# Delta-rule scan in pairs of heads, and the first projection product ahead of the last tile's turn

### What does this kernel compute?

```python
def gated_delta_chunked(q, k, v, g, beta):
...
    u, w = sol[..., :dv], sol[..., dv:]
...
    def step(state, inp):
        u_n, w_n, qd_n, qk_n, ku_n, d_n = inp
        v_new = u_n - jnp.einsum('bhcd,bhdv->bhcv', w_n, state)
        o_n = jnp.einsum('bhcd,bhdv->bhcv', qd_n, state) + jnp.einsum('bhij,bhjv->bhiv', qk_n, v_new)
        state = d_n[..., None, None] * state + jnp.einsum('bhcd,bhcv->bhdv', ku_n, v_new)
        return state, o_n
...
def mix_gla_gdn(h, w_in, gla_w2, gla_b, gla_norm, conv_w, a_log, dt_bias, gdn_norm, w_out):
...
    ob = rms_norm(from_chunks(ob), gdn_norm) * jax.nn.silu(zb.reshape(bsz, s, GDN_HEADS, GDN_DV).astype(f32))
    o = jnp.concatenate([oa.reshape(bsz, s, GLA_V), ob.reshape(bsz, s, GDN_V)], axis=-1).astype(h.dtype)
    return o @ w_out
```

### Which lines change?

The scan's steps are done for heads 0 and 1 (bank 4) and heads 2 and 3 (bank 5) by themselves, each with semaphore steps of its own. TensorE issues `up` right behind `ws`, and the next tile's transposes and the turn of the output behind `up`. The intra-chunk output goes to bank 0 for every tile, and the turned output to bank 1, which it shares with the inter-chunk product. `mod_sums` for layer 0 uses three banks and not four; its second pair of rows moves behind the scan. The projection's banks are numbered from another start, its job (0, 0) is issued ahead of the last tile's `turn_output_b`, and TensorE waits for named steps there instead of for the barrier; the other engines keep the barrier. In GLA's preparation one `tensor_tensor` becomes a `scalar_tensor_tensor` with the factor 1.0.

```diff
@@ -291,11 +291,11 @@
...
         GDP_DVE = Steps(sem("gdn_prep_dve"), ["kb", "vb"])
-        GDN_DVE = Steps(sem("gdn_dve"), ["vn0", "s0", "vn1", "s1"])
+        GDN_DVE = Steps(sem("gdn_dve"), [f"{n}{c}{g}" for c in range(2) for n in ("vn", "s") for g in "ab"])
         GDH_DVE = Steps(sem("gdn_norm_dve"), ["osum", "var", "n1", "n2", "n3", "rstd", "on"])
...
         GDO_ACT = Steps(sem("gdn_out_act"), ["oT"])
-        GDN_PE = Steps(sem("gdn_pe"), ["ws0", "up0", "ws1", "up1", "o"])
+        GDN_PE = Steps(sem("gdn_pe"), [f"{n}{c}{g}" for c in range(2) for n in ("ws", "up") for g in "ab"] + ["o"])
         GDO_PE = Steps(sem("gdn_out_pe"), ["oT"])
@@ -508,7 +508,7 @@
...
         sums = ring[:, 0].rearrange("p k f -> p (k f)")[:, 0:2 * D]
-        MOD_BANKS = [(2, 3, 6, 7), (0, 1, 2, 3)]
+        MOD_BANKS = [(3, 6, 7), (0, 1, 2, 3)]
 
@@ -632,7 +632,12 @@
...
         LOGIT_BANK = 3
-        O_BANKS = (0, 5)
+
+        def out_bank(t, n):
+            return (2 * t + n + 2) % 3
+
+        O_BANK, INTER_BANK = 0, 1
+        PAIR_BANKS = (("a", 4, 0), ("b", 5, 2))
         GATE_BANK, UP_BANK, TURN_BANK, Y_BANK, X_BANK = 3, 0, 1, 4, 6
@@ -1251,8 +1256,11 @@
...
                 pe.wait_ge(GDH_DVE.sem, GDH_DVE.at(t, "on"))
+                pe.wait_ge(GDN_ACT.sem, GDN_ACT.at(min(t + 1, TT - 1), "oi"))
+                if t == TT - 1:
+                    pe.wait_ge(GDO_ACT.sem, GDO_ACT.at(t - 1, "oT"))
                 for hd in range(HEADS):
-                    ins = turn(bank(O_BANKS[t % 2])[:, cols(hd)], on_b[:, hd])
+                    ins = turn(bank(INTER_BANK)[:, cols(hd)], on_b[:, hd])
                 ins.then_inc(GDO_PE.sem, GDO_PE.one("oT"))
@@ -1263,13 +1271,14 @@
...
                     pe.wait_ge(GDN_ACT.sem, GDN_ACT.at(t - 1, "oi"))
+                    pe.wait_ge(GDH_DVE.sem, GDH_DVE.at(t - 1, "osum"))
                 for hd in range(HEADS):
                     for r in halves():
-                        mm(bank(O_BANKS[t % 2])[r, cols(hd)], qkt[r, HEADS * t + hd], vn[r, hd], start=True, stop=True)
+                        mm(bank(O_BANK)[r, cols(hd)], qkt[r, HEADS * t + hd], vn[r, hd], start=True, stop=True)
                 for hd in range(HEADS):
...
                         at_ = 3 + P * t + CHUNK * c
-                        ins = mm(bank(1)[r, cols(hd)], qkvT[:, hd, at_:at_ + CHUNK], st_b[:, (2 * t + c) % 3, hd], start=True, stop=True)
+                        ins = mm(bank(INTER_BANK)[r, cols(hd)], qkvT[:, hd, at_:at_ + CHUNK], st_b[:, (2 * t + c) % 3, hd], start=True, stop=True)
                 ins.then_inc(GDN_PE.sem, GDN_PE.one("o"))
@@ -1277,28 +1286,29 @@
...
                 for c, r in enumerate(halves()):
-                    if c:
-                        pe.wait_ge(GDN_DVE.sem, GDN_DVE.at(t, "s0"))
-                    elif t:
-                        pe.wait_ge(GDN_DVE.sem, GDN_DVE.at(t - 1, "s1"))
-                    for hd in range(HEADS):
-                        ins = mm(bank(4)[r, cols(hd)], wt_b[:, b, c, hd], st_b[:, (2 * t + c) % 3, hd], start=True, stop=True)
-                    ins.then_inc(GDN_PE.sem, GDN_PE.one(f"ws{c}"))
+                    for g, bk, h0 in PAIR_BANKS:
+                        if c:
+                            pe.wait_ge(GDN_DVE.sem, GDN_DVE.at(t, f"s0{g}"))
+                        elif t:
+                            pe.wait_ge(GDN_DVE.sem, GDN_DVE.at(t - 1, f"s1{g}"))
+                        for hd in (h0, h0 + 1):
+                            ins = mm(bank(bk)[r, cols(hd - h0)], wt_b[:, b, c, hd], st_b[:, (2 * t + c) % 3, hd], start=True, stop=True)
+                        ins.then_inc(GDN_PE.sem, GDN_PE.one(f"ws{c}{g}"))
+                    for g, bk, h0 in PAIR_BANKS:
+                        pe.wait_ge(GDN_DVE.sem, GDN_DVE.at(t, f"vn{c}{g}"))
+                        if c == 0:
+                            pe.wait_ge(GDP_ACT.sem, GDP_ACT.at(t, "ku"))
+                        for hd in (h0, h0 + 1):
+                            ins = mm(bank(bk)[:, cols(hd - h0)], ku_b[r, b, hd], vn[r, hd], start=True, stop=True)
+                        ins.then_inc(GDN_PE.sem, GDN_PE.one(f"up{c}{g}"))
                     if c == 0 and ahead:
...
                         turn_output_b(t - 2)
-                    if not ahead:
-                        if c == 0:
-                            pe.wait_ge(GDP_ACT.sem, GDP_ACT.at(t, "u"))
-                            pe.wait_ge(sums_in, 16)
-                        mod_sums(0, 2 * c, 2 * c + 2)
-                    pe.wait_ge(GDN_DVE.sem, GDN_DVE.at(t, f"vn{c}"))
-                    if c == 0:
-                        pe.wait_ge(GDP_ACT.sem, GDP_ACT.at(t, "ku"))
-                    for hd in range(HEADS):
-                        ins = mm(bank(4)[:, cols(hd)], ku_b[r, b, hd], vn[r, hd], start=True, stop=True)
-                    ins.then_inc(GDN_PE.sem, GDN_PE.one(f"up{c}"))
+                    if c == 0 and not ahead:
+                        pe.wait_ge(GDP_ACT.sem, GDP_ACT.at(t, "u"))
+                        pe.wait_ge(sums_in, 16)
+                        mod_sums(0, 0, 2)
                 if ahead:
@@ -1325,18 +1335,22 @@
...
 
+            def project_job(l, t, n):
+                c, j = first[("abo", 0) if l == 0 else ("swo", 1)] + n, 8 * l + 2 * t + n
+                if t == 0:
+                    pe.wait_ge(chunk_in[c % RING], loaded(c))
+                if 2 * t + n >= 3:
+                    pe.wait_ge(outp_dve.sem, outp_dve.at(j - 3, "tmp"))
+                for k in range(KD):
+                    ins = mm(bank(out_bank(t, n)), oT[:, k, cols(t)], slot(c)[:, k], start=(k == 0), stop=(k == 7))
+                ins.then_inc(outp_pe.sem, outp_pe.one("job"))
+
             def project_out(l):
-                c0 = first[("abo", 0) if l == 0 else ("swo", 1)]
+                j = 8 * l + 7
                 for t in range(TT):
                     for n in range(2):
-                        j = 8 * l + 2 * t + n
-                        if t == 0:
-                            pe.wait_ge(chunk_in[(c0 + n) % RING], loaded(c0 + n))
-                        if 2 * t + n >= 3:
-                            pe.wait_ge(outp_dve.sem, outp_dve.at(j - 3, "tmp"))
-                        for k in range(KD):
-                            ins = mm(bank((2 * t + n) % 3), oT[:, k, cols(t)], slot(c0 + n)[:, k], start=(k == 0), stop=(k == 7))
-                        ins.then_inc(outp_pe.sem, outp_pe.one("job"))
+                        if l or t or n:
+                            project_job(l, t, n)
                     if t:
@@ -1594,11 +1608,17 @@
...
                 gdn(t)
+            mod_sums(0, 2, 4)
             turn_output_b(TT - 2)
             mod_sums(0, 4, 8)
+            pe.wait_ge(GLN_ACT.sem, GLN_ACT.at(0, "oT3"))
+            pe.wait_ge(GDO_ACT.sem, GDO_ACT.at(0, "oT"))
+            project_job(0, 0, 0)
             turn_output_b(TT - 1)
-            nc.tensor.drain().then_inc(phase_done, 1)
-            pe.wait_ge(phase_done, 3 * 3)
+            pe.sem_inc(phase_done, 1)
+            pe.wait_ge(GDH_DVE.sem, GDH_DVE.at(TT - 1, "osum"))
+            pe.wait_ge(GDO_ACT.sem, GDO_ACT.at(TT - 1, "oT"))
+            pe.wait_ge(MOD_ACT[0].sem, MOD_ACT[0].at(0, "r7"))
             project_out(0)
...
@@ -1855,12 +1875,12 @@
...
                 act.wait_ge(GDO_PE.sem, GDO_PE.at(t, "oT"))
-                f(oT[:, HEADS:2 * HEADS, cols(t)], bank(O_BANKS[t % 2], HEADS, P)).then_inc(GDO_ACT.sem, GDO_ACT.one("oT"))
+                f(oT[:, HEADS:2 * HEADS, cols(t)], bank(INTER_BANK, HEADS, P)).then_inc(GDO_ACT.sem, GDO_ACT.one("oT"))
 
...
                 act.wait_ge(GDN_PE.sem, GDN_PE.at(t, "o"))
-                by_head(oi_b, bank(1), pexp[:, 5, t]).then_inc(GDN_ACT.sem, GDN_ACT.one("oi"))
+                by_head(oi_b, bank(INTER_BANK), pexp[:, 5, t]).then_inc(GDN_ACT.sem, GDN_ACT.one("oi"))
 
@@ -1876,19 +1896,17 @@
...
                     gdn_inter(t - 1)
-                    if t >= 2:
-                        put_output_b(t - 2)
                     gdn_squares(t - 1)
+                if t >= 2:
+                    put_output_b(t - 2)
                 if ahead:
                     gdn_k_rows(t + 1)
-                else:
-                    put_mod(0, 0, 2)
                 if t:
...
                 else:
-                    put_mod(0, 2, 4)
+                    put_mod(0, 0, 2)
 
@@ -2075,8 +2093,9 @@
...
             gdn_inter(TT - 1)
+            put_mod(0, 2, 4)
+            gdn_squares(TT - 1)
             put_output_b(TT - 2)
-            gdn_squares(TT - 1)
             gdn_root(TT - 1)
@@ -2348,7 +2367,8 @@
...
                     r = slice(CHUNK * c, CHUNK * c + CHUNK)
-                    ins = v.tensor_tensor(ku[r, t % 2, c], pqk[r, t, 256:512], ekb_all[r, t], ALU.mult)
+                    ins = v.scalar_tensor_tensor(out=ku[r, t % 2, c], in0=pqk[r, t, 256:512], scalar=1.0, in1=ekb_all[r, t],
+                                                 op0=ALU.mult, op1=ALU.mult)
```

(19 more changed lines are left out.)

### Where does the old version spend its time?

The page is one execution under the profiler, slowest core; times in us unless marked ns, Lnnn a source line. Parts: engine busy times, 40 slices in busy tenths (PEclk is TensorE's granted clock), DMA queues, the critical chain, the costliest instruction groups (busy, mean ns, idle before and its releaser), DMA issues. The chain is left out here.

```text
span 1445.5 us, 16580 instructions
## 1 busy us (share of the span) xinstructions
PE 1247.7 (86%) x6560; PEld 947.2 (66%) x6560; DVE 1058.6 (73%) x1240; ACT 695.8 (48%) x901; POOL 326.0 (23%) x134
## 2 busy tenths in 40 slices
PE   4897994777889869999999949967897799999992
PEld 4676883557754558888888744435446688888882
DVE  4477986756344649999999946868266499999994
ACT  6222433031231317777777623128422477777770
POOL 2000000400000012565565200000000054654441
PEclk8899997888689879999999969988996899999997
DMA  9788355016212548999999365453016599999955
GB/s 329 247 281 313 121 166 197 15 45 236 88 57 89 199 169 325 379 393 376 374 380 377 141 243 178 148 208 126 0 44 247 186 365 374 379 385 389 378 202 193
DMA packets 63828, 337.52 MB, mean 234 GB/s; under 512 B 11933, under 2 KB 12446, under 8 KB 49668
## 3 DMA queue, kind: packets, MB, share of 16 engines
q1 hardware_dynamic: 52212, 313.68, 58.2%
q0 software_dynamic: 11392, 22.39, 4.4%
q10 hardware_dynamic: 144, 0.35, 0.1%
HBM read 324.92 MB, written 28.84 MB: 245 GB/s over the span
## 5 line engine op out<-in xcount | busy, mean ns | idle before, releaser
L1473 PE MATMUL ps<-ring_r,work_r 128*128 128x512 f32 x536 | 212.4, 396 | 0.0
L2524 DVE TENSOR_TENSOR ring_r<-ring,early_mod_r 128x2048 fp32r<-128x2048 f32 x76 | 188.9, 2516 | 27.1 <-ACT early_mod_r L1626 26.7
L1471 PE MATMUL ps<-early_mod_r,work_r 128*128 128x512 f32 x468 | 186.9, 399 | 9.3 <-DVE work_r L2827 4.7
L1626 ACT ACTIVATE work<-ps 128x512 f32<-128x512 f32 (+3 forms) x121 | 80.3, 671 | 232.2 <-PE ps L1473 133.7
L1472 PE MATMUL ps<-early_mod_r,work_r 128*128 128x512 f32 x468 | 183.3, 392 | 0.0
L864 POOL TENSOR_TENSOR work<-work,early_mod 128x1024 f32<-128x1024 f32 x30 | 146.1, 4871 | 152.4 <-ACT work L1626 152.4
L1626 ACT ACTIVATE work_r<-ring 128x2048 fp32r<-128x2048 f32 (+2 forms) x83 | 129.6, 1582 | 64.8 <-PE ps L990 64.8
L981 PE MATMUL ps<-const,work 128*128 128x128 f32 (+1 forms) x696 | 105.3, 295 | 52.8 <-ACT work L1626 23.9
L1626 ACT ACTIVATE early_mod_r<-ring 128x2048 fp32r<-128x2048 f32 x79 | 147.5, 1909 | 0.3 <-PE ps L1473 0.2
L1471 PE MATMUL ps<-work_r 128*128 128x512 f32 x324 | 132.1, 408 | 7.6 <-DVE work_r L2827 4.7
L981 PEld LDWEIGHTS ps<-const,work 128*128 128x128 f32 (+1 forms) x696 | 89.5, 153 | 74.9 <-issue 25.9
(11 more groups left out here) (326 smaller groups left out, 2341.7 us busy)
## 6 DMA issues: line engine op xcount, KB each, us to landing
ring<-in_moe_w_up_dram SPq DMA_DIRECT2D x33, 2048.0 KB, 10.7
early_mod<-in_ada_w_dram SPq DMA_DIRECT2D x80, 512.0 KB, 4.6
ring<-in_moe_w_gate_dram SPq DMA_DIRECT2D x19, 2048.0 KB, 9.6
hT<-in_moe_w_down_dram SPq DMA_DIRECT2D x16, 2048.0 KB, 9.9
ring<-in_moe_w_down_dram SPq DMA_DIRECT2D x15, 2048.0 KB, 10.2
work<-in_moe_w_gate_dram SPq DMA_DIRECT2D x14, 2048.0 KB, 10.5
ring<-in_ab_w_in_dram SPq DMA_DIRECT2D x6, 2048.0 KB, 9.9
ring<-in_ada_w_dram SPq DMA_DIRECT2D x8, 1024.0 KB, 14.3
```

What stands on the lines that cost most here:

```text
L1471: mm(out, a_lo, w_hi, start=first_, stop=False)
L1473: return mm(out, a_hi, w_lo, start=False, stop=last_)
L1626: return nc.scalar.activation(out, in_, fn, **kw)
L2524: v.tensor_tensor(half_of(l, m, half, True), half_of(l, m, half), highs[(2 * m + half) % MHIGHS].bitcast(F32), ALU.subtract).then_inc(SV.s ...
```

### How fast was the old version?

| | us |
|---|---|
| median of 3 runs | 1436.57 |
| lowest and highest | 1431.82, 1445.03 |
| the profiled execution, its own time | 1447.54 |
| the profiled execution, its span | 1445.5 |
| TensorE matmul busy in it | 1247.7 (86%) |
| VectorE busy | 1058.6 (73%) |
| ScalarE busy | 695.8 (48%) |

### What was expected?

The prediction took a serial chain between TensorE and VectorE as the bound where the change acts; 5 (scan) + 1.5 (last tile) + 1.5 (projection's start) = 8 us saved, giving 1428.5 us, range 1419 to 1438.

### Did it help?

The edit saved 1.1% of the run time.

| | before | after |
|---|---|---|
| median of 20 runs, us | 1441.12 | 1424.16 |
| lowest and highest, us | 1431.82, 1450.97 | 1417.80, 1434.71 |
| span of the profiled execution, us | 1445.5 | 1421.1 |
| its mean granted TensorE clock | 0.909 | 0.917 |

The ratio is 0.9887 with a 95% interval of 0.9866 to 0.9908: 16.3 us faster (1441.12 x 0.0113), between 13 and 19. The time before is the median of 20 runs here; the first three gave 1436.57.

What follows compares the result with a forecast made beforehand.

Steps and rivals of the forecast that it cites:

- a serial chain between TensorE and VectorE: In the scan: this chain, not either engine's work, bounds the kernel; second-half products start 4.80 us after the first's (tile 2).
- the four tiles' sum: Scan, tiles 0 to 3: 0.6 us less per first half and 0.7 per second half, 5 us in all.
- the term of its own: Last tile: two sums of 1.99 us leave the space between W·S and the second half's update, 1.5 us more saved.
- The scan's term: Scan with pairs of heads: first half 4.2 us, 0.6 less; second half 0.7 less by overlap; 5 us over four tiles.
- The hand-over: From the last output product to the projection: job 0 at 5.6 us, job 1 at 13.9 to 15.8, 1.5 us saved.
- The wait for ScalarE: Before the projection: with one bank fewer the last sum waits for ScalarE, so job 0 was put at 5.6 us.
- The strongest counter-argument: Pairs double the hand-overs: 16 extra at 0.3 us each, no overlap, first job again at 8.9 us, giving 1442 us.
- The changed multiply in GLA's preparation: In GLA's preparation: the changed multiply was taken as costing or saving nothing.

Runs made afterwards that it cites:

- the hand-over alone: Kernel before with only the projection's start changed (job (0, 0) before the last turn, named waits, three banks for layer 0's sums): 1436.45 us against 1440.70, ratio 0.9985.

### Why the prediction came out as it did

**The outcome.** The prediction was 1428.5 us, 8 below the 1436.57 measured by then. Measured were 1424.16, 16.3 us (13 to 19) below before: inside the range, in the forecast direction, and about double the gain. Faster by over 1% had been given a chance of 0.14, and that is what came out (1.13%, interval 0.92 to 1.34). That the measured time lies only 4.3 us from the forecast is in part luck: before was put at 1436.57 from three runs and came out at 1441.12 over twenty, and this 4.6 us covers half of the gain that was missed.

**The main cause.** The gain lies in the scan: with the changed scan and the old barrier the kernel took 1424.75 us, 15.6 below before and as much as with the whole change. In the two traces the scan fell from 57.5 to 39.2 us, from two sources. One is TensorE's clock: in the old scan it stood at 1.2 GHz through tile 0 and for about half of tiles 1 and 2 (granted clock 0.50, 0.75, 0.77), with TensorE waiting 2.07 us for VectorE in each of them; with the waits nearly gone it rose within tile 0 and stayed at 2.4 GHz. With nothing changed but spare transposes put into those waits, the chain as it was, tile 2 fell from 14.54 to 11.48 us and the scan by 10.7 us to 46.8, and the kernel got faster by 5.5 us (1.0 to 9.8). The other 7.6 us of the traces, down to 39.2, are the shorter chain. Which of the two is the larger is not settled: by these traces it is the clock, by the timed runs the spare transposes give 5.5 of the 16.3 us. An estimate from both: 16.3 less the chain's 7.6 and the 2.1 at the projection's start leaves 6.6 us for the clock.

**The chain was read rightly.** The prediction saw a serial chain between TensorE and VectorE and gave its shortening 5 us over four tiles and 1.5 more in the last one, 6.5 in all. The step from the filled old scan to the new one, both at 2.4 GHz from the end of tile 0, is 7.6. Tile 2's first half fell by 1.08 us, not 0.6, as 0.14 us of waiting for the subtraction was left where half a microsecond was reckoned; the second half, up to the solve, fell by 0.63, forecast 0.7. The last tile, at 2.4 GHz in both traces, fell from 9.66 to 6.89: 2.8 us, of which 1.3 were in the four tiles' sum and 1.5 in the term of its own. Not all of that is saved: two sums, 1.8 us of TensorE's time, moved from this tile to behind the scan.

**The step that failed.** The scan's term was 0.6 us for each tile's first half and 0.7 for its second, and of what follows it says only that "the solve behind it starts that much sooner". That takes the clock of the old trace as given and puts the shorter chain on top; a rise of the clock had no term. But the clock moved with the idle time which the change removed. The solve and the output products behind the second half, with the last records of the update, took 6.78 us in tile 2 before, and 4.03 with the spare transposes in the waits and the order as it was; in the changed kernel they took 3.86. In whole tiles, the old scan with the spare transposes was shorter by 4.24, 3.35 and 3.06 us in tiles 0, 1 and 2, together the 10.7 us. The evidence was in the trace of before, though in none of the rows that the prediction lists: 16 records with an output of 64x128 took 1.97 us in tile 2, and equal ones 1.09 in the last tile. The Trainium skill, in "TensorE: Matmul & The Clock Gate", section "A second HAM failure mode: psum-queue depth-cycling", says that a TensorE which idles briefly and often between groups of matmuls can swing between its two clocks. The old scan's trace agrees: waits of 0.85 and 1.22 us in every tile went with 0.75 and 0.77 of the full clock in tiles 1 and 2. Other traces agree less: with all four heads at once and the transposes behind the update, TensorE waited 0.85 us twice a tile and kept 2.4 GHz.

**The hand-over had the right size for another reason.** The prediction put job 0 of the projection at 5.6 us behind the last output product, job 1 at 13.9 to 15.8, and 1.5 us saved. The traces show 5.8, 14.0 and 2.1 saved. The wait for ScalarE that the prediction saw there is not in the changed kernel's trace: the two sums that moved behind the scan fill that place. And most of the 2.1 is the clock in job 0, which VectorE could read 8.94 us after its start in the old trace, at 0.81 of the full clock; with the changed scan and the old barrier it was 7.24 us, at the full clock, and in one trace of the old scan and the old barrier, with a few spare transposes, 7.24 as well. With the changed scan and the old barrier job 0 was through 15.0 us behind the last output product, so the early start by itself is 1.0 us. With the hand-over alone the kernel took 1436.45 us against 1440.70, a ratio of 0.9985 (0.9954 to 1.0016); with the new scan and the old barrier it took 1424.75, as much as with both. Its worth was not measurable.

**The strongest counter-argument did not come.** It was that the pairs double the hand-overs between the engines, 16 more at 0.3 us each, for 1442 us in all (1436.57 and 4.8 make 1441.4). No run shows such a price: the waits for VectorE that were left in the scan are at most 0.22 us each, and tiles 1 and 2 got shorter in every part. The changed multiply in GLA's preparation was taken as nothing: its eight instructions lasted 0.42 to 4.63 us each before and after alike.

**Which part of the change does it.** Without the pairs but with the new order the scan took 44.2 us (1432.37 us in all, 9.8 below before); with the pairs but the old order 39.7 us (1427.58, 13.1 below). In its trace either one kept the clock at 2.4 GHz from tile 1 on. At that clock, tiles 1 and 2 together took 22.5 us with the old chain (and the spare transposes in its waits), 22.1 with the new order alone, 20.2 with the pairs alone and 19.5 with both: the pairs bring most of the shorter chain.

**What stays open.** The traces show 20.4 us less for the changed part, the timed runs 16.3, and the filled old scan shows 10.7 against 5.5. One trace is one execution, and that of before was a slow one, 6.4 us above the median of its twenty. The point at which the clock rises moved between traces of the same scan (39.2 and 42.5 us), so some executions of before may have had the higher clock sooner than its trace; how often was not measured. Nor is it shown what decides the clock, beyond that less idle time went with more of it: with two spare transposes in place of five and four, tiles 1 and 2 had the same waits of 0.85 and 0.48 us in their second halves, and the clock was 0.76 in one and 1.00 in the other. At 1.2 GHz only tile 0 prices the chain: 18.87 us with the old one, 16.14 with the new one, whose clock rose at its very end.

### What carries over to other kernels?

Before pricing a chain's waits, look at the granted clock of the stretch: if it stands between half and full, the waits may cost twice, once as idle time and once as slow products elsewhere in the tile. A cheap test is to fill the waits with work that nobody reads; if the tile gets shorter, the clock is a term of its own, and by how much it gets shorter is its size in that trace. Time several executions as well: here the trace gave 10.7 us and the timed runs 5.5. And where two engines hand a serial state back and forth, splitting each step by independent heads can hide the wait for one half behind the work on the other: here TensorE's idle time in tile 2 fell from 2.07 to 0.29 us. Beside such pairs the order of the independent fill-in work mattered little here (0.4 us of a tile of 10).

### What did the hardware show that was not expected?

Extra work made the kernel faster: nine spare transposes in each of three tiles, 27 in all, saved 5.5 us (1.0 to 9.8). In one trace each, four in a tile brought the clock up for good a tile later than nine did (tile 2 at 11.48 us, tile 1 still at 14.32); the timed runs show no difference between them. No wait of TensorE for VectorE in the old scan's first three tiles was longer than 1.22 us, and the clock still stood at 1.2 GHz for 18.9 us in the old tile 0, with TensorE busy 16.8 of them; in the kernel without pairs it stayed at 2.4 GHz through tile 1 with TensorE busy 9.0 of 11.0 us, a smaller share. The same 16 records count as busy for 1.97 us at 1.2 GHz and for 1.09 at 2.4 GHz. And the end of the waits did not bring the clock up at once: in one trace of the new scan TensorE was busy without a break for 15.2 us (360.28 to 375.5) at 1.2 GHz, and in another the clock rose 8.3 us after the scan's start.
